# Gate rows of an mLSTM step: chunk sums as the bias of ScalarE's exponentials, and a later split of the last row

## The chip, the cores and the metric

The kernel runs on one core of one Trainium2 chip. The metric is device time in microseconds (us) of one execution. Before the change three executions took 2618.24, 2618.31 and 2608.22 us (median 2618.24).

## What is computed

One layer of a hybrid decoder over 2048 prompt tokens and 8 x 4 sample tokens, width 1024, all in fp32. Cut to its core:

```python
u = rmsnorm(x, g_mix) @ w_in            # q, k, v, input and forget gates, o, conv B, C, h
i = 15 * tanh((ig + b_ig) / 15);  f = log_sigmoid(fg + b_fg)     # 4 heads, one row each
# per chunk, with b the running sum of f and m the carried maximum:
mt      = maximum(b + m, max_s(b_t - b_s + i_s))
w_inter = exp(b + m - mt)               # weight of the carried state, per token
s       = (q k^T) * exp(b_t - b_s + i_s - mt)
h       = (w_inter * q C + s v) / maximum(|den|, exp(-mt))
wk      = exp(b_last - b + i - m_new)   # weight of a key in the new state
x += concat(sigmoid(o) * headnorm(h), short_conv) @ w_out
x += (silu(f @ w_gate) * (f @ w_up)) @ w_down
x += sigmoid(x @ w_pg) * rmsnorm(p @ w_ple)
```

The gate rows of this case are the per-token quantities of `w_inter`, `wk` and `exp(-mt)`: four rows (one a head) of up to 704 tokens.

## The kernel before, in words

The tokens are worked off in three passes, called supers: two of 704 prompt tokens, and one of 640 prompt and 32 sample tokens. A pass does the whole layer for its tokens before the next begins. The large matrix products are done by a scheme of seven products for a 2 x 2 block of operands (P1 to P7); every operand is split into a rounded high part and a low part, and a product is 12 matmuls (4 slices of the contraction, three combinations each: lines 608, 609, 610). Within a pass the input projection is 12 pairs of weight blocks, and its products are numbered s = 0, 1, 2, ..., seven to a pair. After each product an `in_after(s)` function of each engine issues whatever side work is placed at that number. Each engine runs its instructions strictly in the order written; semaphores tie the engines together. There is no planner: the step numbers are the schedule.

Per product, ScalarE rounds a weight block four products ahead of its use (line 1294; in passes 1 and 2 many of these are instead DMAs of stored parts, issued from ScalarE's queue, line 1286), GpSimd makes its low part (line 2688), and VectorE makes the sums of weight blocks (lines 1771 to 1787) and adds up the PSUM results (lines 1824 to 1849). ScalarE empties P1's bank (line 1323) and, at s = 18, the bank of P2 (line 1326), which product s = 21 takes again. VectorE frees the bank that product s = 20 takes with line 1824 at s = 17.

The gate rows run beside this. VectorE at s = 13: running sum and running maximum (`gate_scans`). VectorE at s = 15: `gate_weights`, lines 2101 to 2112, that is R1 = B - M, CS = G - B, W = R1 + carry of the chunk (`mprev`), LF = CS + R1 at the chunk's end. Then it raises `rows_made`. VectorE at s = 17: `gate_parts`, lines 2118 to 2120: R1 is split into a rounded part `R1_high` and a rest, both put in `R1_parts`. ScalarE at s = 18, behind line 1326: `gate_exps`, line 1409, three exponentials over the whole rows, W, LF and EM. TensorE at s = 21 turns the rows into columns, at s = 23 and 25 spreads W over the partitions, and from s = 29 on reads `R1_parts`.

In passes 1 and 2 the previous pass's output tiles y go through the same steps (`Y_STEPS` = 7, 10, 13, 17, 20, 24): TensorE transposes tile t into banks 3 and 4 (line 732), ScalarE, one step later, takes the squares (line 1389), GpSimd the inverse root (lines 2718 to 2720), VectorE scales the tile and frees the banks (line 2042). Tile 3 goes in at s = 17, its squares stand in ScalarE's order at s = 18 behind line 1326, and tile 4 needs its banks at s = 20.

Of the kernel before, what the change touches and what calls it, by code (L numbers as in the profile page):

```python
# [6 lines left out]
ACT = mybir.ActivationFunctionType  # L7
# [4 lines left out]
P = 128  # L12
D = 1024
KC = D // P
NH, DK, DV = 4, 64, 128
# [6 lines left out]
NB_S, NT_S = 8, 4  # L22
# [4 lines left out]
NTILE = 6  # L27
QSCALE = DK ** -0.5
NEG = -1e30
HI = 32  # L30
# [136 lines left out]
def build(nc, x_prompt, x_sample, p_prompt, p_sample, state_C, state_n, state_m, state_conv, g_mix, w_in,  # L167
# [150 lines left out]
    end, duo_raws = {}, []  # L318
# [188 lines left out]
    with ExitStack() as ctx:  # L507
        bank = [ctx.enter_context(nc.psum_tensor(f"bank{b}", [P, 512], F32)) for b in range(8)]

        def sem(name):  # L510
            return ctx.enter_context(nc.semaphore(name))
# [11 lines left out]
        xin_in = [sem(f"xin_in{t}") for t in range(NTILE)]  # L523
        x_sq, x_root = sem("x_sq"), sem("x_root")
        x_stored = [sem(f"x_stored{g}") for g in range(2)]
        rows_g, lf_abs, lf_soft, softcap, rows_made, rows_exp, parts_clear, parts_made = (
            sem(n) for n in ("rows_g", "lf_abs", "lf_soft", "softcap", "rows_made", "rows_exp", "parts_clear", "parts_made"))
        v_ready, staged_q, staged_qw = sem("v_ready"), sem("staged_q"), sem("staged_qw")
        sq_done, root_in, root_done, sigmoided = sem("sq_done"), sem("root_in"), sem("root_done"), sem("sigmoided")
        z_made, conv_made, gated, merged = sem("z_made"), sem("conv_made"), sem("gated"), sem("merged")  # L530
# [35 lines left out]
        def _(pe):  # L566
# [187 lines left out]
            def chunk_scores(q, c):  # L754
                t0, n = q.tiles[c]
                tok = slice(t0, t0 + n)
                sample = c >= q.nch
                mask = (causal_s[:, :, :].rearrange("p b t -> p (b t)") if sample else causal[:, 0:n]).unsqueeze(1)
                pe.wait_ge(parts_made, q.n + 1)
                take(3)  # L760
                nc.tensor.matmul(bank[3][0:n, 0:NH * n].rearrange("p (h t) -> p h t", h=NH), identb[:, 0:n],
                                 mask.to_broadcast([P, NH, n]), start=True, stop=False, skip_group_check=True)
                for h in range(NH):
                    o = bank[3][0:n, h * n:(h + 1) * n]
                    last = nc.tensor.matmul(o, pick[:, h:h + 1].to_broadcast([P, n]), R1_parts[:, tok], start=False, stop=True,
                                            skip_group_check=True)
                filled(("E", q.n, c), 3, last)
                pe.wait_ge(staged_q, STAGED[(q.n, c)])
                take(4)
                for h in range(NH):  # L770
                    last = nc.tensor.matmul(bank[4][0:n, h * n:(h + 1) * n], q.X[:, 2 + h // 2, tok], qz[:, h, 0:n],
                                            start=True, stop=True)
                filled(("S", q.n, c), 4, last)
                take(5)
                for j in range(PAIRS):
                    last = nc.tensor.transpose(bank[5][0:n, j * P:(j + 1) * P], q.X[:, 2 + j, tok], ident[:, :])
                filled(("K", q.n, c), 5, last)
                take(7)
                for h in range(NH):
                    last = nc.tensor.transpose(bank[7][0:n, h * P:(h + 1) * P], q.X[:, 4 + h, tok], ident[:, :])  # L780
                filled(("V", q.n, c), 7, last)
# [86 lines left out]
                    filled(("lf", q.n, b), bk, last)  # L868

            def gate_columns(q):  # L870
                pe.wait_ge(rows_exp, 3 * (q.n + 1))
                take(5)
                for r, row in enumerate((CS, LF, EM)):
                    for t, (t0, n) in enumerate(q.tiles):
                        col = (r * NTILE + t) * NH
                        last = nc.tensor.transpose(bank[5][0:n, col:col + NH], row[0:NH, t0:t0 + n], ident[0:NH, 0:NH])
                filled(("columns", q.n), 5, last)
# [190 lines left out]
        def _(sp):  # L1068
# [84 lines left out]

            def sample_states_in():
                sp.wait_ge(*written[("columns", 2)])
                sp.wait_ge(parts_made, 3)
                for j in range(PAIRS):
                    sp.dma_start(Cs[:, j, :, 0:DV], state_C[0, :, 2 * j:2 * j + 2].rearrange("b hh d e -> (hh d) b e"))\
                        .then_inc(states_in, 16)
# [102 lines left out]
        def _(act):  # L1262
# [142 lines left out]

            def gate_exps(q):
                act.wait_ge(rows_made, q.n + 1)
                for row, src, scale in ((EM, M, -1.0), (W, W, 1.0), (LF, LF, 1.0)):
                    nc.scalar.activation(row[0:NH, 0:q.T], src[0:NH, 0:q.T], ACT.Exp, scale=scale).then_inc(rows_exp, 1)

            def chunk_exps(q, c):
                n = q.tiles[c][1]
# [31 lines left out]
            def rows_split_out():  # L1444
                act.wait_ge(*written["rows"])
                act.wait_ge(*written[("columns", 2)])
                act.wait_ge(parts_made, 3)
# [28 lines left out]
            def in_after(q):  # L1476
                def after(s):
# [5 lines left out]
                        y_squares(supers[q.n - 1], Y_STEPS.index(s - 1), (3, 4))  # L1483
                    if s == 9:
                        gate_soft(q)
                    if s == 18:
                        gate_exps(q)
                    if s == 27 and q.sample:
                        rows_split_out()
# [239 lines left out]
        def _(dve):  # L1729
# [368 lines left out]
            def gate_weights(q):  # L2098
# [1 line left out]
                dve.wait_ge(parts_clear, NTILE * (q.n + 1))  # L2100
                link(nc.vector.tensor_tensor(R1[0:NH, 0:T], B[0:NH, 0:T], M[0:NH, 0:T], sub))
                link(nc.vector.tensor_tensor(CS[0:NH, 0:T], G[0:NH, 0:T], B[0:NH, 0:T], sub))
                whole = TP // P * P
                spans = [(0, whole, P, 0)]
                spans.append((TP, T, NT_S, NTILE) if q.sample else (whole, TP, TP - whole, q.nch - 1))
                for a, z, n, m0 in spans:
                    k = (z - a) // n
                    r1 = R1[0:NH, a:z].rearrange("p (c n) -> p c n", n=n)
                    link(nc.vector.tensor_tensor(W[0:NH, a:z].rearrange("p (c n) -> p c n", n=n), r1,
                                                 mprev[:, m0:m0 + k].unsqueeze(2).to_broadcast([NH, k, n]), add))  # L2110
                    end = R1[0:NH, a + n - 1:z:n].unsqueeze(2).to_broadcast([NH, k, n])
                    link(nc.vector.tensor_tensor(LF[0:NH, a:z].rearrange("p (c n) -> p c n", n=n),
                                                 CS[0:NH, a:z].rearrange("p (c n) -> p c n", n=n), end, add))
                dve.sem_inc(rows_made, 1)

            def gate_parts(q):
                T = q.T
                link(nc.vector.tensor_copy(R1_high[0:NH, 0:T], R1[0:NH, 0:T]))
                link(nc.vector.tensor_tensor(R1_parts[0:NH, 0:T], R1[0:NH, 0:T], R1_high[0:NH, 0:T], sub))
                nc.vector.tensor_copy(R1_parts[HI:HI + NH, 0:T], R1_high[0:NH, 0:T]).then_inc(parts_made, 1)  # L2120

            def gate_columns(q):
                n = q.tiles[5][1]
# [133 lines left out]
            def in_after(q):  # L2257
                def after(s):
# [24 lines left out]
                    if s == 15:  # L2283
                        if q.sample:
                            sample_scans(q)
                        gate_weights(q)
                    if s == 17:
                        gate_parts(q)
                    if s == 22:
                        gate_columns(q)  # L2290
# [628 lines left out]
```

## Time and profile before

| what | value |
|---|---|
| runs shown | 2618.24, 2618.31, 2608.22 us |
| span of the profiled execution | 2611.0 us |
| PE (TensorE) busy | 2487.7 us, 95% |
| VectorE / ScalarE / GpSimd busy | 1491.2 / 906.9 / 1050.4 us |
| mean granted TensorE clock | 0.984 |

The profile's span, from first to last instruction, is 2611.0 us. The time of that very execution is not given apart from it; the runs' median lies 7.2 us above the span. PE is the matmul side of TensorE, PEld its weight loads, DVE VectorE, ACT ScalarE, POOL GpSimd; a "q" behind the name is that engine's instruction queue. Times in timelines count from the start of the span. A busy engine that waits for nothing sets the pace; here that is PE, so what matters is where PE stands idle and who ends that wait.

### The profile page before, as it was taken

What the parts mean: (1) busy time and instruction counts of PE and PEld (TensorE: products, weight loads), DVE (VectorE), ACT (ScalarE), POOL (GpSimd) and SP (SyncE); (2) the same over time, 40 slices, a digit from 0 to 9 for tenths busy, and PEclk for the clock granted to TensorE, in tenths of its full rate; (3) what the DMA queues carried; (4) which work ended last, traced back from release to release, by engine and by line L of the source; (5) the groups of instructions that cost most, each with busy time, mean ns of one, the idle gap of its engine ahead of it and who ended that gap; (6) DMA issues with size and microseconds to landing.
All of it is one profiled execution on the core that took longest, in us unless ns stands there. A gap on an engine that the chain in (4) does not pass through costs nothing.

```text
span 2611.0 us, 41191 instructions
## 1 busy us (share of the span) xinstructions
PE 2487.7 (95%) x15829; PEld 2430.8 (93%) x15829; DVE 1491.2 (57%) x2287; ACT 906.9 (35%) x1688; POOL 1050.4 (40%) x864
## 2 busy tenths in 40 slices
PE   8898888999999999999999999999999999999998
PEld 7898788999999998999999999998899999999997
DVE  7667887665555683466643333468357664333355
ACT  5344453343334543334322121354134432212133
POOL 5666655576666342222332122333223232312233
PEclk8999899999999999999999999999999999999999
DMA  5656635576566746575556545575557555565545
GB/s 187 211 176 227 219 134 186 185 275 225 207 229 226 234 147 205 162 236 178 193 167 202 170 150 174 178 235 180 175 172 243 184 191 170 194 201 162 170 145 172
DMA packets 285046, 501.04 MB, mean 192 GB/s; under 512 B 18427, under 2 KB 182612, under 8 KB 284342
## 3 DMA queue, kind: packets, MB, share of 16 engines
q1 hardware_dynamic: 212182, 273.59, 31.1%
q10 hardware_dynamic: 72672, 224.82, 26.3%
q8 instruction: 129, 2.11, 0.3%
q14 instruction: 63, 0.52, 0.1%
HBM read 374.70 MB, written 123.65 MB: 191 GB/s over the span
## 4 chain that ended last, share of the span: by engine, by line
PE 72%; DVE 8%; DMA 4%; issue 3%; POOL 2%; ACT 1%; DVEq 0%; POOLq 0%; ACTq 0%; SPq 0%
PE bank L608 23%; PE bank L610 22%; PE bank L609 22%; DMA wring<-weight_parts 2%; POOL wring L2688 1%; DVE qlo L1797 1%; DMA xs<-x_prompt 1%; PE bank L732 1%; DVE ess L2410 1%; PE bank L743 1%; DMA wraw<-w_gate 0%; PE bank L797 0%; PE bank L803 0%; DVE wraw L1787 0%; DMA y_prompt<-y_rows 0%
## 5 line engine op out<-in xcount | busy, mean ns | idle before, releaser
L2688 POOL TENSOR_TENSOR wring<-wraw,wring 128x512 fp32r<-128x512 f32 x531 | 777.1, 1471 | 1214.9 <-ACT wring L1294 1210.5
L608 PE MATMUL bank<-qhi,wring 128*128 128x352 f32 (+1 forms) x3588 | 1172.9, 327 | 74.8 <-DVE u L1908 14.4
L610 PE MATMUL bank<-qhi,wring 128*128 128x352 f32 (+1 forms) x3588 | 1157.5, 323 | 0.0
L609 PE MATMUL bank<-qlo,wring 128*128 128x352 f32 (+1 forms) x3588 | 1155.6, 322 | 0.0
L608 PEld LDWEIGHTS bank<-qhi,wring 128*128 128x128 f32 x3588 | 683.6, 191 | 97.9 <-issue 84.6
L609 PEld LDWEIGHTS bank<-qlo,wring 128*128 128x128 f32 x3588 | 683.4, 190 | 0.0
L610 PEld LDWEIGHTS bank<-qhi,wring 128*128 128x128 f32 x3588 | 681.4, 190 | 0.0
L1294 ACT ACTIVATE wring<-wraw 128x512 fp32r<-128x512 f32 x531 | 331.3, 628 | 721.0 <-PE bank L610 553.5
L608 PE MATMUL bank<-hid,wring 128*128 128x352 f32 (+1 forms) x1056 | 340.6, 323 | 12.5 <-DVE wide L2493 7.4
L610 PE MATMUL bank<-hid,wring 128*128 128x352 f32 (+1 forms) x1056 | 339.3, 321 | 0.0
L609 PE MATMUL bank<-hid,wring 128*128 128x352 f32 (+1 forms) x1056 | 338.3, 320 | 0.0
L2493 DVE TENSOR_TENSOR wide<-wide,bank 128x352 f32<-128x352 f32 (+1 forms) x288 | 147.9, 514 | 293.9 <-PE bank L610 293.9
L608 PEld LDWEIGHTS bank<-hid,wring 128*128 128x128 f32 x1056 | 199.5, 189 | 16.6 <-issue 13.0
L609 PEld LDWEIGHTS bank<-hid,wring 128*128 128x128 f32 x1056 | 200.3, 190 | 0.0
L610 PEld LDWEIGHTS bank<-hid,wring 128*128 128x128 f32 x1056 | 199.3, 189 | 0.0
L1858 DVE TENSOR_TENSOR u<-t,bank 128x352 f32<-128x352 f32 (+1 forms) x84 | 43.1, 514 | 188.9 <-PE bank L610 188.8
L2688 POOL TENSOR_TENSOR wring<-s,wring 128x512 fp32r<-128x512 f32 x74 | 111.2, 1514 | 63.0 <-ACT wring L1294 62.5
L1851 DVE TENSOR_TENSOR u<-t,bank 128x352 f32<-128x352 f32 (+1 forms) x87 | 44.5, 511 | 134.3 <-PE bank L610 105.7
L1576 ACT ACTIVATE hid<-sl 128x704 fp32r<-128x704 f32 (+3 forms) x69 | 52.1, 754 | 188.3 <-DVE sl L1829 180.4
L2427 DVE TENSOR_TENSOR hid<-sl,hid 128x704 fp32r<-128x704 f32 (+3 forms) x69 | 101.7, 1486 | 10.0 <-ACT hid L1576 8.6
L1323 ACT ACTIVATE t<-bank 128x352 f32<-128x352 f32 (+1 forms) x123 | 56.3, 457 | 136.0 <-PE bank L610 136.0
L1294 ACT ACTIVATE wring<-s 128x512 fp32r<-128x512 f32 x74 | 45.7, 628 | 93.1 <-PE bank L610 49.9
(321 smaller groups left out, 2440.4 us busy)
## 6 DMA issues: line engine op xcount, KB each, us to landing
wring<-weight_parts ACTq DMA_DIRECT2D x418, 512.0 KB, 4.5
weight_parts<-wring SPq DMA_DIRECT2D x201, 512.0 KB, 4.0
wraw<-w_down SPq DMA_DIRECT2D x33, 1024.0 KB, 7.0
wraw<-w_in SPq DMA_DIRECT2D x14, 1024.0 KB, 7.0
wraw<-w_gate SPq DMA_DIRECT2D x11, 1024.0 KB, 6.1
wraw<-w_up SPq DMA_DIRECT2D x11, 1024.0 KB, 5.9
wraw<-w_in SPq DMA_DIRECT2D x44, 256.0 KB, 4.8
wraw<-w_gate SPq DMA_DIRECT2D x44, 256.0 KB, 4.1
```

The source lines that it names most:

```text
L608: nc.tensor.matmul(o, hi, mh, start=begins, stop=False, skip_group_check=True)
L609: nc.tensor.matmul(o, hi, ml, start=False, stop=False, skip_group_check=True)
L610: return nc.tensor.matmul(o, lo, mh, start=False, stop=ends, skip_group_check=True)
L732: last = nc.tensor.transpose(bank[bk][0:n, c * P:(c + 1) * P], q.X[:, m * 4 + c, t0:t0 + n], ident[:, :])
L1294: nc.scalar.activation(whi[e % RING][:, :].rearrange("p (k n) -> p k n", k=k), w.src, ACT.Copy).then_inc(hi_done, 1)
L1323: nc.scalar.activation(t1[n % 2][:, 0:q.N], bank[a][:, 0:q.N], ACT.Copy).then_inc(free[a], 1)
L1576: nc.scalar.activation(hid[:, 0, x, blk], sl[:, c, blk], ACT.Copy).then_inc(h_hi, 1)
L1851: nc.vector.tensor_tensor(w2, t, c, add).then_inc(fc, 1)
L1858: nc.vector.tensor_tensor(w3, w2 if first else t, d, add).then_inc(fd, 1)
L2427: nc.vector.tensor_tensor(hid[:, 1, x, blk], sl[:, c, blk], hid[:, 0, x, blk], sub).then_inc(h_lo, 1)
L2493: last = nc.vector.tensor_tensor(x, x, bank[bk][:, 0:q.N], add)
L2688: nc.gpsimd.tensor_tensor(wlo[e % RING][:, :].rearrange(v, k=k), w.src, whi[e % RING][:, :].rearrange(v, k=k), ALU.subtract).then_inc(lo_d ...
```

## The change

The two whole-row additions (W and LF) leave VectorE for the prompt tokens. ScalarE makes each exponential by chunk with the addend as its bias: W = exp(R1 + mprev[chunk]) and LF = exp(CS + R1[chunk end]). That is 12 exponentials of 4 x 128 (the last two of 4 x 64) in passes 0 and 1, and 10 of 4 x 128 with 2 of 4 x 32 in pass 2, in place of two whole-row ones. The two rounded copies of R1 (`R1_high`, `R1_parts[HI]`) go from VectorE to ScalarE as well. VectorE's subtraction for `R1_parts` moves from s = 17 to s = 21 and waits for ScalarE. ScalarE's `gate_exps` moves from s = 18 to s = 17, so that it stands ahead of the emptying of P2's bank (line 1326, in the changed kernel 1327) and of the squares of y tile 3 (line 1389, now 1390).

```diff
             def gate_columns(q):
-                pe.wait_ge(rows_exp, 3 * (q.n + 1))
+                pe.wait_ge(rows_exp, q.n + 1)
...
             def gate_exps(q):
                 act.wait_ge(rows_made, q.n + 1)
-                for row, src, scale in ((EM, M, -1.0), (W, W, 1.0), (LF, LF, 1.0)):
-                    nc.scalar.activation(row[0:NH, 0:q.T], src[0:NH, 0:q.T], ACT.Exp, scale=scale).then_inc(rows_exp, 1)
+                nc.scalar.activation(R1_high[0:NH, 0:q.T], R1[0:NH, 0:q.T], ACT.Copy).then_inc(highs_made, 1)
+                nc.scalar.activation(R1_parts[HI:HI + NH, 0:q.T], R1[0:NH, 0:q.T], ACT.Copy).then_inc(parts_made, 1)
+                nc.scalar.activation(EM[0:NH, 0:q.T], M[0:NH, 0:q.T], ACT.Exp, scale=-1.0)
+                for c, (t0, n) in enumerate(q.tiles[0:q.nch]):
+                    tok, end = slice(t0, t0 + n), slice(t0 + n - 1, t0 + n)
+                    nc.scalar.activation(W[0:NH, tok], R1[0:NH, tok], ACT.Exp, bias=mprev[:, c:c + 1])
+                    last = nc.scalar.activation(LF[0:NH, tok], CS[0:NH, tok], ACT.Exp, bias=R1[0:NH, end])
+                if q.sample:
+                    nc.scalar.activation(W[0:NH, q.TP:q.T], W[0:NH, q.TP:q.T], ACT.Exp)
+                    last = nc.scalar.activation(LF[0:NH, q.TP:q.T], LF[0:NH, q.TP:q.T], ACT.Exp)
+                last.then_inc(rows_exp, 1)
...
-                    if s == 18:
+                    if s == 17:
                         gate_exps(q)
...
             def gate_weights(q):
-                whole = TP // P * P
-                spans = [(0, whole, P, 0)]
-                spans.append((TP, T, NT_S, NTILE) if q.sample else (whole, TP, TP - whole, q.nch - 1))
-                for a, z, n, m0 in spans:
...
+                if q.sample:
...
                 dve.sem_inc(rows_made, 1)
 
             def gate_parts(q):
-                T = q.T
-                link(nc.vector.tensor_copy(R1_high[0:NH, 0:T], R1[0:NH, 0:T]))
-                link(nc.vector.tensor_tensor(R1_parts[0:NH, 0:T], R1[0:NH, 0:T], R1_high[0:NH, 0:T], sub))
-                nc.vector.tensor_copy(R1_parts[HI:HI + NH, 0:T], R1_high[0:NH, 0:T]).then_inc(parts_made, 1)
+                dve.wait_ge(highs_made, q.n + 1)
+                dve.wait_ge(rows_exp, q.n + 1)
+                dve.wait_ge(parts_made, 2 * q.n + 1)
+                nc.vector.tensor_tensor(R1_parts[0:NH, 0:q.T], R1[0:NH, 0:q.T], R1_high[0:NH, 0:q.T], sub).then_inc(parts_made, 1)
...
-                    if s == 17:
+                    if s == 21:
                         gate_parts(q)
```

In the changed kernel the readers of `parts_made` wait for twice the count. Line numbers shift by 1 on ScalarE up to `gate_exps` and by 10 on VectorE.

ScalarE's order in pass 1 around s = 17 and 18, first before the change. `junk` with `y_sums` are the squares of y tile 3, `wide_50<-bank` is the emptying of P2's bank, `R<-R` are the gate rows, and the DMA rows are weight parts for later products.

```order
L1286 DMA wring_76<-weight_parts 128x1024
L1326 ACTIVATE wide_50<-bank 128x352
L1389 ACTIVATE junk,y_sums<-bank 128x512 x2
L1409 ACT_TABLE_LOAD
L1409 ACTIVATE R<-R 4x704 x3
L1286 DMA wring_77<-weight_parts 128x1024
```

And after the change, the same place:

```order
L1409 ACTIVATE R_high<-R 4x704
L1410 ACTIVATE R_parts<-R 4x704
L1411 ACT_TABLE_LOAD
L1411 ACTIVATE R<-R 4x704
L1414 ACTIVATE R<-R,mprev 4x128
L1415 ACTIVATE R<-R 4x128
...
L1287 DMA wring_76<-weight_parts 128x1024
L1327 ACTIVATE wide_50<-bank 128x352
L1390 ACTIVATE junk,y_sums<-bank 128x512 x2
L1287 DMA wring_77<-weight_parts 128x1024
```

One table load and three activations stood behind the bank and the squares; now one table load and fifteen activations stand ahead of them, and of one DMA (`wring_76`) that stood ahead of them all.

VectorE's order in pass 0 from s = 15 to s = 19, before the change. `u_114`, `u_113` and `wide_49` are the sums of PSUM banks, `s` and `wraw` the sums of weight blocks.

```order
L2102 TENSOR_TENSOR R<-R 4x704
L2109 TENSOR_TENSOR R<-R,mprev 4x640
L2112 TENSOR_TENSOR R<-R 4x640
L2109 TENSOR_TENSOR R<-R,mprev 4x64
L2112 TENSOR_TENSOR R<-R 4x64
L1771 TENSOR_TENSOR s_71<-wraw_68 128x512
...
L1824 TENSOR_TENSOR wide_49<-u_114,bank 128x352
L2118 CAST R_high<-R 4x704
L2119 TENSOR_TENSOR R_parts<-R,R_high 4x704
L2120 COPY R_parts<-R_high 4x704
L1779 TENSOR_TENSOR s_72<-s_71,wraw_68 128x512
```

And after the change, to s = 21:

```order
L2112 TENSOR_TENSOR R<-R 4x704
L1781 TENSOR_TENSOR s_71<-wraw_68 128x512
L1793 TENSOR_TENSOR wraw_68<-wraw_68 128x4x128
L1857 TENSOR_TENSOR u_113<-t_0_111,bank 128x352
L1859 TENSOR_TENSOR u_114<-u_114,bank 128x352
L1834 TENSOR_TENSOR wide_49<-u_114,bank 128x352
L1789 TENSOR_TENSOR s_72<-s_71,wraw_68 128x512
L1834 TENSOR_TENSOR wide_49<-u_114,bank 128x352
L1834 TENSOR_TENSOR wide_49<-u_113,bank 128x352
L2127 TENSOR_TENSOR R_parts<-R,R_high 4x704
```

Four additions are gone from ahead of the first `wide_49` result of s = 17, two casts are gone, and one subtraction stands four steps later.

## Rows read from the trace of the kernel before

**Rows 1.** The page: chain that ended last; a group: busy, mean ns | idle before.

```profile
PE 72%; DVE 8%; DMA 4%; issue 3%; POOL 2%; ACT 1%; DVEq 0%; POOLq 0%; ACTq 0%; SPq 0%
...
L2688 POOL TENSOR_TENSOR wring<-wraw,wring 128x512 fp32r<-128x512 f32 x531 | 777.1, 1471 | 1214.9 <-ACT wring L1294 1210.5
```

**Rows 2.** Timeline, PE, pass 0: start, duration, instruction, [idle before, who ended it].

```profile
86.44 0.63 PE L608 MATMUL bank<-qhi,wring 128*128 128x352 f32 x1 [6.63 <-DVE wide L1824]
...
90.09 0.49 PE L608 MATMUL bank<-qhi,wring 128*128 128x352 f32 x1
...
92.36 0.32 PE L608 MATMUL bank<-qhi,wring 128*128 128x352 f32 x1
```

**Rows 3.** Timeline, VectorE, pass 0, s = 15 to 17.

```profile
78.13 1.87 DVE L2102 TENSOR_TENSOR R<-R 4x704 f32<-4x704 f32 x1
80.03 1.77 DVE L2109 TENSOR_TENSOR R<-R,mprev 4x640 f32<-4x640 f32 x1
81.83 0.81 DVE L2112 TENSOR_TENSOR R<-R 4x640 f32<-4x640 f32 x1
82.68 0.21 DVE L2109 TENSOR_TENSOR R<-R,mprev 4x64 f32<-4x64 f32 x1
...
83.39 0.69 DVE L1771 TENSOR_TENSOR s<-wraw 128x512 f32<-128x512 f32 x1 [0.24 <-DVE R L2112]
...
85.77 0.52 DVE L1824 TENSOR_TENSOR wide<-u,bank 128x352 f32<-128x352 f32 x1
```

**Rows 4.** Timeline, ScalarE, pass 0, s = 18.

```profile
85.45 0.45 ACT L1326 ACTIVATE wide<-bank 128x352 f32<-128x352 f32 x1
85.92 1.28 ACT L1409 ACT_TABLE_LOAD   x1
87.21 2.15 ACT L1409 ACTIVATE R<-R 4x704 f32<-4x704 f32 x3
```

**Rows 5.** Line 1418 (four exponentials with a bias): ns min/median/max, first and last start.

```profile
L1418 ACT ACTIVATE expE<-bank,cols x4: 359/368/376, 114.9 to 115.7; 128x128 f32<-128x128 f32 x4
```

**Rows 6.** PE by stretch: us, PE busy (matmuls), granted clock, DMA share, GB/s.

```profile
86.40:89.90 3.50, 3.46 (x12) 0.50 0.52 210
...
408.50:411.90 3.40, 3.40 (x14) 0.62 0.32 112
...
1824.40:1827.80 3.40, 2.56 (x16) 1.00 0.98 347
```

**Rows 7.** Waits of PE from 404 to 410 us: total, times, longest.

```profile
PE bank L608 <- DVE u L1851: 3.7, 1, 3.7
```

**Rows 8.** Timeline, VectorE, pass 1.

```profile
978.55 0.88 DVE L2102 TENSOR_TENSOR R<-R 4x704 f32<-4x704 f32 x1
...
985.83 1.41 DVE L2042 SCALAR_TENSOR_TENSOR y_rows<-bank,y_roots,gain_row 128x512 f32<-128x512 f32 x2
```

**Rows 9.** Timeline, ScalarE, pass 1, s = 18.

```profile
981.75 0.47 ACT L1326 ACTIVATE wide<-bank 128x352 f32<-128x352 f32 x1 [6.00 <-PE bank L610]
...
983.31 0.20 ACT L1389 ACTIVATION_READ_ACCUMULATOR junk<-bank 128x1 f32 x1
```

**Rows 10.** Timeline, GpSimd, pass 1, root of y tile 2.

```profile
975.12 0.20 POOL L2718 TENSOR_TENSOR y_roots<-y_sums 128x1 f32<-128x1 f32 x1 [3.13 <-ACTq L1392]
...
975.68 0.54 POOL L2720 TENSOR_TENSOR y_roots<-y_roots,neg_half 128x1 f32<-128x1 f32 x1
```

**Rows 11.** Timeline, PE, pass 1, end of s = 20 and y tile 4.

```profile
985.43 0.32 PE L610 MATMUL bank<-qhi,wring 128*128 128x352 f32 x1
986.64 1.31 PE L732 MATMUL bank<-ident,wide 128*128 128x128 f32 x8 [0.89 <-DVE y_rows L2042]
```

**Rows 12.** Timeline, VectorE, pass 2.

```profile
1819.52 0.85 DVE L2102 TENSOR_TENSOR R<-R 4x672 f32<-4x672 f32 x1
```

**Rows 13.** Timeline, PE, pass 2, start of s = 20 and y tile 4.

```profile
1824.40 0.39 PE L608 MATMUL bank<-qhi,wring 128*128 128x336 f32 x1 [1.62 <-DVE wide L1824]
...
1827.33 1.32 PE L732 MATMUL bank<-ident,wide 128*128 128x128 f32 x8 [0.84 <-DVE y_rows L2042]
```

More of the change, by code:

```diff
@@ L525, in build @@
         x_stored = [sem(f"x_stored{g}") for g in range(2)]
-        rows_g, lf_abs, lf_soft, softcap, rows_made, rows_exp, parts_clear, parts_made = (
-            sem(n) for n in ("rows_g", "lf_abs", "lf_soft", "softcap", "rows_made", "rows_exp", "parts_clear", "parts_made"))
+        rows_g, lf_abs, lf_soft, softcap, rows_made, rows_exp, parts_clear, parts_made, highs_made = (
+            sem(n) for n in ("rows_g", "lf_abs", "lf_soft", "softcap", "rows_made", "rows_exp", "parts_clear", "parts_made",
+                             "highs_made"))
         v_ready, staged_q, staged_qw = sem("v_ready"), sem("staged_q"), sem("staged_qw")
@@ L758, in chunk_scores @@
                 mask = (causal_s[:, :, :].rearrange("p b t -> p (b t)") if sample else causal[:, 0:n]).unsqueeze(1)
-                pe.wait_ge(parts_made, q.n + 1)
+                pe.wait_ge(parts_made, 2 * (q.n + 1))
                 take(3)
@@ L1155, in sample_states_in @@
                 sp.wait_ge(*written[("columns", 2)])
-                sp.wait_ge(parts_made, 3)
+                sp.wait_ge(parts_made, 2 * 3)
                 for j in range(PAIRS):
@@ L1446, in rows_split_out @@
                 act.wait_ge(*written[("columns", 2)])
-                act.wait_ge(parts_made, 3)
+                act.wait_ge(parts_made, 2 * 3)
                 nc.scalar.activation(tails[:, :, 0:2 * NB_S], bank[6][:, 0:64].rearrange("p (x r) -> p x r", x=4), ACT.Copy)\
@@ L2102, in gate_weights @@
                 link(nc.vector.tensor_tensor(CS[0:NH, 0:T], G[0:NH, 0:T], B[0:NH, 0:T], sub))
-                whole = TP // P * P
-                spans = [(0, whole, P, 0)]
-                spans.append((TP, T, NT_S, NTILE) if q.sample else (whole, TP, TP - whole, q.nch - 1))
-                for a, z, n, m0 in spans:
[L2107 to L2113, printed above, removed]
+                if q.sample:
+                    by_batch = "p (b t) -> p b t"
+                    r1 = R1[0:NH, TP:T].rearrange(by_batch, t=NT_S)
+                    link(nc.vector.tensor_tensor(W[0:NH, TP:T].rearrange(by_batch, t=NT_S), r1,
+                                                 mprev[:, NTILE:].unsqueeze(2).to_broadcast([NH, NB_S, NT_S]), add))
+                    link(nc.vector.tensor_tensor(LF[0:NH, TP:T].rearrange(by_batch, t=NT_S),
+                                                 CS[0:NH, TP:T].rearrange(by_batch, t=NT_S),
+                                                 r1[:, :, NT_S - 1:].to_broadcast([NH, NB_S, NT_S]), add))
                 dve.sem_inc(rows_made, 1)
             def gate_parts(q):
-                T = q.T
-                link(nc.vector.tensor_copy(R1_high[0:NH, 0:T], R1[0:NH, 0:T]))
-                link(nc.vector.tensor_tensor(R1_parts[0:NH, 0:T], R1[0:NH, 0:T], R1_high[0:NH, 0:T], sub))
-                nc.vector.tensor_copy(R1_parts[HI:HI + NH, 0:T], R1_high[0:NH, 0:T]).then_inc(parts_made, 1)
+                dve.wait_ge(highs_made, q.n + 1)
+                dve.wait_ge(rows_exp, q.n + 1)
+                dve.wait_ge(parts_made, 2 * q.n + 1)
+                nc.vector.tensor_tensor(R1_parts[0:NH, 0:q.T], R1[0:NH, 0:q.T], R1_high[0:NH, 0:q.T], sub).then_inc(parts_made, 1)
             def gate_columns(q):
```

## The prediction, made before the changed kernel ran

> **What bounds the kernel now.** I read the page first. TensorE is busy 95% of the span (the small table above) and holds 72% of the chain that ended last, ScalarE only 1% [rows 1]. So the time of VectorE and ScalarE costs nothing in itself; it counts only where TensorE stands waiting for it. The change touches one place in each of the three passes, products s = 15 to 21 of the input projection, so I read the timeline of each engine there and looked for TensorE's idle stretches and who ended them.
>
> Pass 0: TensorE waits 6.63 us before product s = 20 [rows 2]. What ends the wait is VectorE's line 1824, which starts at 85.77 [rows 3]. Followed back, VectorE has no gap ahead of it but 0.24 us: the gate rows are what it was busy with. Afterwards the granted clock is 0.50 [rows 6] and a matmul starts every 0.29 us (12 from 86.44 to about 89.96) where it later does so every 0.16; it is back at full rate a little before 92.36 [rows 2]. Of these 5.5 us, half, about 2.8 us, is loss by the clock.
>
> Pass 1: no wait on the gate rows. The only idle stretch is 0.89 us, before y tile 4 at 986.64, ended by VectorE's line 2042 of tile 3 [rows 11]. The chain is: bank of P2 emptied at 981.75, when TensorE had filled it (ScalarE idle 6.00 us before), then the squares, up to 983.51 [rows 9], then GpSimd's root, then line 2042 at 985.83 [rows 8].
>
> Pass 2: 1.62 us on line 1824 before s = 20, and 0.84 us before y tile 4 [rows 13].
>
> **What VectorE loses.** In pass 0 the four additions run from 80.03 to 83.39, of which the last 0.24 is the wait for their own end, and a like one stays: 3.1 us [rows 3]. All of it lies on the chain that ends TensorE's wait. In pass 1 the same additions are in no wait. In pass 2 the two large ones go, 0.8 us each by the undisturbed row of the pair in [rows 3], so 1.6 us, which is the whole wait of 1.62 before s = 20. The two casts behind line 1824 go too, and the subtraction moves to s = 21; nothing of TensorE waits for `R1_parts` before s = 29, so both are worth nothing directly. The subtraction's new wait on ScalarE holds VectorE's queue behind it: the sum of weights and the results of pair 3. By then ScalarE has finished in every pass by the sums below, so I take 0; without that cover it would cost what ScalarE is late.
>
> **What ScalarE gains, and where.** From the raising of `rows_made` on, it now does: two copies of 4x704, one table load, one exponential of 4x704, 12 small ones with a bias. The whole-row forms: three of line 1409 take 2.15 us, so 0.69 from start to start [rows 4], if the last takes 0.77. The load 1.28. The small ones are not in the trace at four partitions; the nearest row is line 1418, 128 elements with a bias, 0.368 us each, 0.27 from start to start [rows 5]. Bounds: no less than 0.12 us each, if the time went by elements alone (0.69 x 128/704); no more than 0.37, if nothing overlapped. I take 0.26 for 128 and 0.2 for 64, the nearest row. Sum: 2 x 0.69 + 1.33 + 0.69 + 10 x 0.26 + 2 x 0.2 + 0.1 for the end = 6.5 us; bounds 4.9 and 7.8. Of these only the 2.15 + 1.28 us at s = 18 were there before, and behind the bank's emptying and the squares, in no one's way.
>
> The Trainium skill weighs this directly. Its page "ScalarE: Activation LUTs", under what the ACTIVATE instruction costs, says that a bias given by a pointer adds about 93 ns, 280 ns + 0.833 ns per element in all, of which neighbours overlap by about 93 ns. An estimate by that page is 0.29 us per small exponential, 0.3 to 0.4 us more in each pass. The same page puts a switch of tables at the load of 1283 ns and a drain of about 1380 ns. The trace agrees with the first (0.368 us for one) and not with the drain: the load begins at 85.92 as line 1326 ends at 85.90, and the exponentials start at 87.21, 1.29 us later [rows 4]. With the drain each pass would be some 1.4 us worse. The sum goes by the rows.
>
> **Pass 0.** `rows_made` comes at 80.05, the end of line 2102 (80.00) and a semaphore. Line 1824 ends 3.1 us earlier, 83.2, and TensorE starts s = 20 at 83.3, which needs 3.5 us at the low clock, so to 86.8. ScalarE ends at 80.1 + 6.5 = 86.6, rounds one weight block (0.5) and empties P2's bank at about 87.1 to 87.55. Product s = 21 takes this bank: it starts at 87.7, where before it started at 90.0. Gain 2.3 us. The wait removed is thus partly replaced by one on ScalarE. Before, the first 6 matmuls of s = 21 still ran at the low clock (0.13 us each, 0.8); now that time is probably over. I take -2.7. Weights are no limit: the block rounded at s = 18 is for s = 22, and its low part, 1.5 us on GpSimd [rows 1], is ready at 88.7; s = 21 takes 1.9 us (12 x 0.16) and its columns stand ahead of s = 22, so the need is at 89.6 or later; the columns want the exponentials (86.6) at 89.6 too.
>
> **Pass 1.** `rows_made` at 979.43 [rows 8]. ScalarE ends at 979.5 + 6.5 = 986.0, not at the 981.75 when the bank was ready. From there the chain of before: emptying and squares 1.76 us [rows 9], GpSimd 1.1 us by the undisturbed root [rows 10] and 0.1 to begin, line 2042's first half 0.73, 0.1 to TensorE: 989.9. Before it was 986.64. So +3.25 us, and TensorE's wait is 0.89 + 3.25 = 4.1 us. After its wait of 3.7 us elsewhere the clock fell to 0.62 over the next 3.4 us [rows 6, 7]; it did not fall after the 1.62 us of pass 2. The same fall costs about 0.5 x 3.4 = 1.7 us. Pass 1: +4.95.
>
> **Pass 2.** `rows_made` at about 1820.8: line 2102 ends at 1820.37 [rows 12], and two additions of the sample's columns follow, 0.2 each as the small one in [rows 3]. ScalarE 6.3 us (rows of 672, the last two small ones 32 wide): 1827.1. Chain of 3.85 us as above: 1830.95, against 1827.33 [rows 13]: +3.6. TensorE no longer waits before s = 20 and so stands idle from 1824.9 to 1830.95, 6 us, near the 6.63 of pass 0; clock loss between 1.7 and 2.8, I take 2.3. Pass 2: +5.9.
>
> **Sum.** -2.7 + 4.95 + 5.9 = +8.2 us. On the profiled span 2611.0 gives 2619.2; on the runs' median, which lies 7.2 above it, 2626.4. Everything behind these places runs by TensorE's pace, so I let nothing absorb it.
>
> **Rivals.** (1) The small exponentials are cheap, 0.12 us. ScalarE then ends 1.6 us sooner in each pass: pass 0 gains 1.6 more and the clock's 0.8 (-4.7); pass 1 loses 1.6 and waits only 2.5 us, where the clock may hold; pass 2 loses 2.0 and 1.7 by the clock. Sum about +0.5, 2619. If the clock also holds in pass 2 and is not lowered in pass 0, -3: 2615, which is the other side, faster. It decides at 0.12 to 0.15 us for one. For it: the cost by elements of long rows. Against: line 1418. (2) The chain of the y tiles is longer: small exponentials 0.37 us (+1.3 in each of three passes), GpSimd's root a microsecond longer than 1.1, as in pass 1, where 2.3 us lie between the squares' end and line 2042 [rows 8, 9] (+1 twice), and the clock low for twice as long in passes 1 and 2 (+1.5). 8.2 + 3.9 + 2 + 1.5 = about +16, 2634. For it: the root of before did take that long, perhaps beside VectorE's work; against: VectorE then has less to do. (3) The delay is taken up further on, by a wait that comes from a DMA or from VectorE at its own pace; then only pass 0 counts, -2.7, 2615.5. Against it: TensorE is busy 95% of the span, so little of its idle time is left to take it up. (4) The change does what it wants: waits before s = 20 vanish with the clock's fall, -3.1 - 2.8 in pass 0, -1.6 in pass 2, and the squares are not late: -7.5, 2611. It would need ScalarE to do 16 instructions in the 2.3 us between 979.45 and 981.75 [rows 8, 9].
>
> **Chances.** Forecast (+4 to +13) 0.62; rival 1: 0.13; rival 2: 0.13; rival 3: 0.08; rival 4: 0.04. Within 0.5% (13 us) is about what a measurement of this kernel can tell from none. The runs of before differ by 10 us among themselves, so the range goes a little wider than the cases: 2612 to 2635; the forecast's own is 2620 to 2632. Faster by over 0.5%: only rival 4 with luck, 0.03. Slower by over 0.5%: most of rival 2 and the upper end of the forecast, 0.17. Within: 0.80.
>
> **What would show it.** In the changed profile: ScalarE's group from the first copy to the last small exponential 6.5 us long in pass 0; TensorE waits before s = 20 in pass 0 of 3.5 us, before s = 21 a wait that ends on line 1327; before y tile 4 waits of about 4 us in pass 1 and 6 us in pass 2, ended by VectorE's line for y; low clock behind both, and a span of about 2619. It is wrong if the small exponentials start every 0.15 us or less, if the waits before tile 4 stay near 0.9, or if a new wait shows at s = 22 to 25 (weights late).

## The result and the profile after

The changed kernel takes 2625.44 us (median of 6 runs, 2622.05 to 2631.33), the kernel before 2615.16 us over its then 6 runs. The ratio of the changed kernel to the one before is 1.0053, with an interval of 1.004 to 1.0065. It is slower, by 10 us by the medians and 14 us by the ratio. Run again beside further runs of the kernel before (median 2613.7 us), the changed kernel took 2622.98 us, ratio 1.0036 (1.0022 to 1.0049). So the two measurements say 0.53% and 0.36%, which is 9 to 14 us. Every kernel below was timed beside further runs of the kernel before, whose median was 2610.74 to 2613.7 us, so the ratios can be compared better than the times.

The page of the changed kernel, with its span, the busy time by engine, and the chain that ended last:

```profile
span 2626.0 us, 41214 instructions
PE 2495.0 (95%) x15829; PEld 2435.3 (93%) x15829; DVE 1480.1 (56%) x2271; ACT 917.0 (35%) x1724; POOL 1051.8 (40%) x864
...
PE 73%; DVE 7%; DMA 4%; issue 3%; POOL 2%; ACT 1%; DVEq 0%; POOLq 0%; ACTq 0%; SPq 0%
```

VectorE has lost 11 us of work and ScalarE has gained 10, as intended. Neither shows in the shares of the chain; compare [rows 1]. The story is in TensorE's waits. The waits of PE follow, two in pass 0, then one in pass 1 and one in pass 2 (total, times, longest):

```profile
PE bank L609 <- DVE wide L1834: 4.4, 1, 4.4
...
PE bank L609 <- ACT wide L1327: 0.3, 1, 0.3
...
PE bank L733 <- DVE y_rows L2052: 4.8, 1, 4.8
...
PE bank L733 <- DVE y_rows L2052: 6.6, 1, 6.6
```

In pass 0 the wait before s = 20 fell from 6.63 us [rows 2] to 4.4, with a small new one for P2's bank behind it. In pass 1 the wait before y tile 4 grew from 0.89 [rows 11] to 4.8, in pass 2 from 0.84 [rows 13] to 6.6, where the 1.62 before s = 20 is gone.

ScalarE in pass 1, a timeline as in [rows 9] (start, duration, instruction, idle before and who ended it):

```profile
977.61 0.79 ACT L1409 ACTIVATE R_high<-R 4x704 fp32r<-4x704 f32 x1 [3.79 <-DVEq L2121]
978.43 0.79 ACT L1410 ACTIVATE R_parts<-R 4x704 fp32r<-4x704 f32 x1
979.24 1.28 ACT L1411 ACT_TABLE_LOAD   x1
980.53 0.79 ACT L1411 ACTIVATE R<-R 4x704 f32<-4x704 f32 x1
981.23 0.39 ACT L1414 ACTIVATE R<-R,mprev 4x128 f32<-4x128 f32 x1
981.52 0.39 ACT L1415 ACTIVATE R<-R 4x128 f32<-4x128 f32 x1
...
984.63 0.44 ACT L1327 ACTIVATE wide<-bank 128x352 f32<-128x352 f32 x1
984.98 0.57 ACT L1390 ACTIVATE junk<-bank 128x512 bf16<-128x512 f32 x1
...
986.16 0.19 ACT L1390 ACTIVATION_READ_ACCUMULATOR junk<-bank 128x1 f32 x1
```

From 977.61 to 984.63 ScalarE does the gate group, 7.0 us. Line 1327, the emptying of P2's bank, follows without a gap: it was kept by the group, where before it had been kept by TensorE [rows 9]. Then the squares. Behind them, on GpSimd, VectorE and TensorE, three timelines of the same kernel:

```profile
987.02 0.54 POOL L2727 TENSOR_TENSOR y_roots<-y_roots,neg_half 128x1 f32<-128x1 f32 x1
...
987.66 1.41 DVE L2052 SCALAR_TENSOR_TENSOR y_rows<-bank,y_roots,gain_row 128x512 f32<-128x512 f32 x2 [5.38 <-POOL y_roots L2727]
...
988.47 1.97 PE L733 MATMUL bank<-ident,wide 128*128 128x128 f32 x8 [4.83 <-DVE y_rows L2052]
```

From the end of ScalarE's group to TensorE's start it is 988.47 - 984.63 = 3.84 us. VectorE itself stands idle 5.38 us in this chain: the engine named as the releaser of TensorE's wait is not its cause.

The granted clock (third number) behind the three waits, of PE by stretch, to be read beside [rows 6]:

```profile
81.60:85.10 3.50, 3.50 (x12) 0.50 0.80 278
...
988.40:991.80 3.40, 3.33 (x14) 0.50 1.00 396
...
1838.20:1841.60 3.40, 3.30 (x14) 0.50 1.01 401
```

After all three waits the engine runs at half its clock (1.2 GHz and not 2.4) for at least 3.4 us. In passes 1 and 2 the mean over the 3.4 us after that is still 0.68 and 0.66.

All kernels here issue the same 15829 matmuls, so the k-th matmul of one can be compared with the k-th of another. I took the time between a pair of matmuls around each place (in the kernel before from 76.1 to 100.0, 970.1 to 1005.1, and 1815.1 to 1856.1 us) in each profile. This holds the waits and the clock's loss of the place, and leaves out how the rest of that execution went.

| kernel | pass 0 | pass 1 | pass 2 | sum, us against before |
|---|---|---|---|---|
| changed kernel | -2.0 | +6.05 | +6.4 | +10.4 |
| changed kernel, again | -1.8 | +6.2 | +5.1 | +9.5 |

The first profile's span is 15 us longer than that of the kernel before. The 4.5 us not in this table lie spread over the rest: -2.9 us ahead of pass 0's place, then +3.0, +2.8 and +1.6 behind the three places. An unchanged kernel differs there as well: the runs of the kernel before take 2602.75 to 2621.56 us, and in the second profile of the changed kernel the +2.8 is -0.9.

### The profile page after: what moved, and what is told of

It is laid out like the page before. It is cut to its first block, busy times and chain, and to the rows that moved or that the text cites. A ratio compares the mean times of both kernels' runs of the same rounds, so it can differ in the third digit from the quotient of the medians.

```text
span 2626.0 us, 41214 instructions
## 1 busy us (share of the span) xinstructions
PE 2495.0 (95%) x15829; PEld 2435.3 (93%) x15829; DVE 1480.1 (56%) x2271; ACT 917.0 (35%) x1724; POOL 1051.8 (40%) x864
## 4 chain that ended last, share of the span: by engine, by line
PE 73%; DVE 7%; DMA 4%; issue 3%; POOL 2%; ACT 1%; DVEq 0%; POOLq 0%; ACTq 0%; SPq 0%
PE bank L609 23%; PE bank L611 22%; PE bank L610 22%; DMA wring<-weight_parts 2%; DVE qlo L1807 1%; POOL wring L2695 1%; DMA xs<-x_prompt 1%; PE bank L733 1%; DVE ess L2417 1%; PE bank L744 1%; DMA wraw<-w_gate 0%; PE bank L798 0%; PE bank L804 0%; DVE wraw L1797 0%; PE bank L722 0%
```

## The experiments

**Group back at s = 18.**

```diff
-                    if s == 17:
+                    if s == 18:
                         gate_exps(q)
```

> The changed kernel with one thing undone: ScalarE's gate group (copies, table load, 13 to 15 exponentials) back at s = 18, behind the emptying of P2's bank and the squares of y tile 3. Theory A (the loss is the 7.0 us of ScalarE standing ahead of the squares of y tile 3, in passes 1 and 2): TensorE's waits before y tile 4 fall from 4.8 and 6.6 us to under 1; in their place it waits for the columns behind s = 21, some 0.5 us in passes 0 and 1 and about 1 us in pass 2; the low clock behind tile 4 is gone; the relief of pass 0 stays (wait of about 4.4 us before s = 20, not 6.6). Time 2612 to 2614, about 12 us under the changed kernel and 1 to 3 under the kernel before. Rival B (the loss lies in the small exponentials wherever they stand, since the columns need them): the waits move to the columns in full, 3 us or more each, and the time stays at 2620 or above.

Measured: 2612.93 us, ratio to the kernel before 1.0011 (1.0 to 1.0022). Waits of PE in passes 1 and 2:

```profile
PE bank L877 <- ACT R L1415: 1.9, 1, 1.9
...
PE bank L877 <- ACT R L1418: 1.7, 1, 1.7
```

No wait before tile 4 is left, and neither is the slow stretch behind it: the three places give -2.0, +1.0, +0.8. One step number undoes 10 us of the places. That is theory A. But the waits for the columns are 1.9 and 1.7 us, where I expected 0.5 and 1: the group now begins behind the squares and takes its 7.0 us from there, and rival B is right to that extent. Behind the 1.9 us in pass 1 the clock stayed at 1.00 over 3.4 us; behind the 1.7 us in pass 2 it was 0.63, and this is why pass 2 loses 0.8 us although its waits are 0.7 us shorter than in the kernel before.

**The move alone, on the kernel before.**

```diff
-                    if s == 18:
+                    if s == 17:
                         gate_exps(q)
```

> The kernel before with one thing done: ScalarE's three whole-row exponentials at s = 17 in place of s = 18, ahead of P2's bank and the squares; additions and casts stay on VectorE. Theory A (what counts is how long ScalarE's group is after the rows are made): here it is 2.15 us, since the table load stands ahead of the wait, so tile 4 comes 1.1 us later in pass 1 and 1.2 in pass 2; waits there 2.0 us each, clock mostly not lowered; pass 0 unchanged. Time 2 to 4 us over the kernel before, 2617 to 2619. Rival C (the place is what costs, not the length): waits before tile 4 of 4 us and more as in the changed kernel, 2622 or above.

Measured: 2615.18 us, ratio 1.0011 (0.9995 to 1.0026), not to be told from no change. The waits before tile 4 were 1.9 us in each of passes 1 and 2, as worked out from the length of the group; so at s = 17 it is the group's length that sets the wait, and rival C falls. The new place alone costs 1 us a pass, the length added to it the rest. The three places give +0.2, +2.4, +2.5, where the waits alone account for 1.0 each. The rest is the clock, which I had not expected to fall behind so short a wait. PE behind the wait in pass 1 and in pass 2:

```profile
985.30:988.70 3.40, 3.40 (x18) 0.74 0.99 377
...
1828.90:1832.30 3.40, 3.40 (x17) 0.67 0.95 381
```

**The copies behind the squares.** The two rounded copies leave the group at s = 17 and go to s = 18, behind the squares.

```diff
             def gate_exps(q):
                 act.wait_ge(rows_made, q.n + 1)
-                nc.scalar.activation(R1_high[0:NH, 0:q.T], R1[0:NH, 0:q.T], ACT.Copy).then_inc(highs_made, 1)
-                nc.scalar.activation(R1_parts[HI:HI + NH, 0:q.T], R1[0:NH, 0:q.T], ACT.Copy).then_inc(parts_made, 1)
...
+            def gate_copies(q):
+                nc.scalar.activation(R1_high[0:NH, 0:q.T], R1[0:NH, 0:q.T], ACT.Copy).then_inc(highs_made, 1)
+                nc.scalar.activation(R1_parts[HI:HI + NH, 0:q.T], R1[0:NH, 0:q.T], ACT.Copy).then_inc(parts_made, 1)
...
                     if s == 17:
                         gate_exps(q)
+                    if s == 18:
+                        gate_copies(q)
```

> The changed kernel with ScalarE's two rounded copies taken out of the group at s = 17 and put at s = 18, behind P2's bank and the squares. Theory A: the group ahead is 1.6 us shorter, so the waits before tile 4 are 3.2 and 5.0 us and not 4.8 and 6.6; with that 3.2 us of time are won, and up to 2 more if the clock is low for a shorter time: 2620 to 2622. Rival C (place, not length): the waits and the time stay, 2625.

Measured: 2613.02 us, ratio 1.0004 (0.999 to 1.0018), where 2620 to 2622 us were expected. Waits before tile 4 in passes 1 and 2, and then ScalarE's timeline in pass 1:

```profile
PE bank L733 <- DVE y_rows L2056: 1.9, 1, 1.9
...
PE bank L733 <- DVE y_rows L2056: 3.7, 1, 3.7
...
969.00 1.28 ACT L1409 ACT_TABLE_LOAD   x1 [1.69 <-PE bank L611]
971.11 0.79 ACT L1409 ACTIVATE R<-R 4x704 f32<-4x704 f32 x1 [0.82 <-DVEq L2125]
...
975.21 0.44 ACT L1327 ACTIVATE wide<-bank 128x352 f32<-128x352 f32 x1
```

Both waits are 2.9 us shorter, not the 1.6 expected. The reason stands in the timeline: with no copy in front, the table load is done at 970.28, while ScalarE still waits for the rows. From the rows on only 4.1 us are left (971.11 to 975.21) of the 7.0. I had counted the load's 1.3 us as fixed; the copies had kept it behind the wait. Three places: -3.2, +0.8, +3.3. In pass 1 the clock stayed at full rate behind the wait of 1.9 us, in pass 2 it fell behind the 3.7:

```profile
979.00:982.40 3.40, 3.35 (x23) 1.00 1.01 398
...
1819.70:1823.10 3.40, 3.40 (x14) 0.50 0.99 396
```

**Only the order in the group.** Group at s = 17, exponentials first, copies last.

```diff
                 act.wait_ge(rows_made, q.n + 1)
-                nc.scalar.activation(R1_high[0:NH, 0:q.T], R1[0:NH, 0:q.T], ACT.Copy).then_inc(highs_made, 1)
-                nc.scalar.activation(R1_parts[HI:HI + NH, 0:q.T], R1[0:NH, 0:q.T], ACT.Copy).then_inc(parts_made, 1)
...
                 last.then_inc(rows_exp, 1)
+                nc.scalar.activation(R1_high[0:NH, 0:q.T], R1[0:NH, 0:q.T], ACT.Copy).then_inc(highs_made, 1)
+                nc.scalar.activation(R1_parts[HI:HI + NH, 0:q.T], R1[0:NH, 0:q.T], ACT.Copy).then_inc(parts_made, 1)
```

> The changed kernel, group still at s = 17, only the order within it altered: exponentials first, the two rounded copies last. Theory A' (a table load that stands first in the group is done while ScalarE waits for the rows, one behind the copies is not): of the 7.0 us only the load's 1.3 us go, the copies still stand ahead of the squares; waits before tile 4 of 3.5 and 5.3 us, time 3 to 4 us under the changed kernel, some 7 over the kernel before. Rival: the load costs nothing either way, waits stay 4.8 and 6.6 and the time that of the changed kernel.

Measured: 2616.03 us, ratio 1.002 (1.0007 to 1.0032). Waits before tile 4: 3.6 and 5.3 us, against 3.5 and 5.3 expected. The load's 1.3 us are thus shown apart from the copies' 1.6 to 1.7, which are the difference to the run before. Three places: -3.3, +4.0, +4.3.

**Tile 4 one product later**, in the changed kernel.

```diff
-Y_STEPS = (7, 10, 13, 17, 20, 24)
+Y_STEPS = (7, 10, 13, 17, 21, 24)
```

> The changed kernel with y tile 4 transposed one product later (s = 21 in place of 20; its squares, root and scaling move along). Theory A: if y tile 4 is all that waits for the late squares, TensorE does product s = 21 (1.9 us) during the wait: the wait ahead of tile 4 falls to about 2.9 and 4.7 us, a wait of some 0 to 0.3 us before s = 21 for P2's bank shows, and the time falls by 4 to 6 us with part of the clock's loss, to 2620. Rival D (P2's bank, emptied late, is the limit as well): the wait moves to s = 21, ended by ScalarE's line 1327, and the time stays within 2 us of 2625.

Measured: 2616.91 us, ratio 1.0029 (1.0017 to 1.004). Waits of PE in pass 1 (two) and pass 2 (two):

```profile
PE bank L609 <- ACT wide L1327: 1.6, 1, 1.6
...
PE bank L733 <- DVE y_rows L2052: 1.1, 1, 1.1
...
PE bank L609 <- ACT wide L1327: 3.3, 1, 3.3
...
PE bank L733 <- DVE y_rows L2052: 0.7, 1, 0.7
```

Together 2.7 and 4.0 us in place of 4.8 and 6.6. Both theories are half right: the product moved ahead of the wait covers its 2 us, but the first thing missing is now P2's bank, which stands behind the same group. Three places: -2.4, +3.35, +5.7.

**The casts alone, on the kernel before.** Copies by ScalarE behind its three exponentials at s = 18, subtraction at s = 21, the additions left on VectorE.

```diff
                     nc.scalar.activation(row[0:NH, 0:q.T], src[0:NH, 0:q.T], ACT.Exp, scale=scale).then_inc(rows_exp, 1)
+                nc.scalar.activation(R1_high[0:NH, 0:q.T], R1[0:NH, 0:q.T], ACT.Copy).then_inc(highs_made, 1)
+                nc.scalar.activation(R1_parts[HI:HI + NH, 0:q.T], R1[0:NH, 0:q.T], ACT.Copy).then_inc(parts_made, 1)
...
-                link(nc.vector.tensor_copy(R1_high[0:NH, 0:T], R1[0:NH, 0:T]))
...
-                    if s == 17:
+                    if s == 21:
                         gate_parts(q)
```

> The kernel before with the casts' part of the change alone: the two rounded copies made by ScalarE behind its three whole-row exponentials at s = 18, the subtraction at s = 21; additions stay on VectorE. Theory A: nothing of TensorE waits for these, so no wait changes: 6.6 us before s = 20 in pass 0, 0.9 and 0.8 us before tile 4, 1.6 us before s = 20 in pass 2. Time that of the kernel before within 2 us. Rival: VectorE, relieved of 1 to 2 us behind line 1824, or ScalarE, 1.6 us later with its weight blocks, changes a wait by more than 1 us.

Measured: 2610.46 us, ratio 1.0 (0.9986 to 1.0014). The waits before s = 20 stayed (6.8 and 1.6 us), but those before tile 4, 0.9 and 0.8 in the kernel before, are gone: without the casts VectorE is sooner with tile 3, and in pass 1 so is GpSimd's root. In the kernel before, two steps of this root (lines 2719 and 2720) took 0.83 and 0.82 us in pass 1, while VectorE's casts ran; here they take 0.19 and 0.54, and the root 1.1 us in place of 2.1. In pass 2 the root took 1.1 us already in the kernel before, so there it is VectorE alone. The three places give +0.2, -1.0, -1.3. So the casts are worth 1 us a pass where tiles are written, which I had put at nothing; the clock time alone cannot show it.

**Both remedies.** Group at s = 18, and in it the copies last.

> The changed kernel with two things altered: ScalarE's group back at s = 18, behind P2's bank and the squares, and within the group the two rounded copies behind the last small exponential. Theory A: ScalarE's work ahead of the squares is nil, and the columns wait only for load, 0.7 and 3.4 us, that is 1.6 us less than with the copies in front, where TensorE waited 1.9 and 1.7 us for the columns; so all waits named stay under 0.5 us, while pass 0 keeps the 2.2 us and pass 2 the 1.6 us that VectorE's relief brings. Sum against the kernel before: -1.7 (pass 0), -0.7 (pass 1), -2.3 (pass 2), about -5 us or 0.2%, under the kernel before by an interval that may exclude 1. Rival B (the small exponentials cost wherever they stand): the columns' waits stay near 1.7 us, and the time is that of the kernel before.

Measured: 2608.98 us, ratio 0.9996 (0.9982 to 1.0009). This missed. The waits for the columns are gone (0.3 and 0), but TensorE now waits before the spreading at s = 23, in pass 1 and in pass 2:

```profile
PE bank L884 <- DVE cols L2134: 0.8, 1, 0.8
...
PE bank L884 <- DVE cols L2134: 1.0, 1, 1.0
```

VectorE's columns are queued behind the scaling of tile 4, whose squares stand on ScalarE behind the copies. Three places: -2.5, +2.0, +0.5. A low clock adds some 1.6 us to pass 1 and 1.9 to pass 2: it was 0.61 and 0.78 over the 3.4 us behind these waits, short as they are. This profile is also of the slowest of the kernel's 12 executions (2620.21 us), so it shows the cause of the new wait but not what the kernel loses in most of them. It is a third place where the length of one group is handed on.

**The group spread out.** Exponentials at s = 18, copies at s = 22 behind the squares of tile 4, subtraction at s = 23; and the same with the exponentials at s = 17 in pass 0, where no y tile stands behind them. The second kernel's edits on the changed kernel, beside the `gate_copies` shown above:

```diff
-                    if s == 17:
+                    if s == (18 if q.n else 17):
                         gate_exps(q)
+                    if s == 22:
+                        gate_copies(q)
...
-                    if s == 21:
-                        gate_parts(q)
                     if s == 22:
                         gate_columns(q)
+                    if s == 23:
+                        gate_parts(q)
```

> The changed kernel with ScalarE's group spread: load and exponentials at s = 18 behind P2's bank and the squares, the two rounded copies at s = 22 behind the squares of tile 4, VectorE's subtraction at s = 23. Theory A: with the copies directly behind the exponentials the squares of tile 4 were late, and TensorE's next wait (0.8 and 1.0 us, before the spreading at s = 23) ended on VectorE's columns, queued behind tile 4's scaling. Here these squares come 1.6 us sooner, so that wait is gone and no other is over 0.5 us in passes 1 and 2 but the 1.1 to 1.4 of before at the first scores. In the three stretches against before: -2 to -2.5 (pass 0), -0.5 to -1 (pass 1), -2 to -2.5 (pass 2), in all -5 us or 0.2%. Rival: the copies at s = 22 delay ScalarE's weight blocks or bank of s = 25, and a wait of over 1 us shows there.

> As the run before it, with the exponentials at s = 17 in pass 0 alone, where no y tile stands behind them. Theory A: P2's bank comes in time there now (load done ahead of the rows, 4.1 us of exponentials), the wait for the columns in pass 0 is nil, so pass 0 gains up to 1 us more than with s = 18 (-3 against -2); passes 1 and 2 alike. Time 0 to 1 us under the run before it, not to be told apart from it by the clock alone.

Measured: 2608.17 us, ratio 0.9976 (0.9966 to 0.9986), and 2605.71 us, ratio 0.997 (0.9956 to 0.9983). Both beat the kernel before, by some 6 and 8 us. The three places give -3.3, -0.6, -2.3 for the first and -3.2, -0.7, -2.3 for the second. Passes 1 and 2 are as expected; pass 0 gave 3.3 us where 2 to 2.5 were expected. Against the second kernel pass 0 gains nothing by s = 17; that expectation missed, and the two are one result. What is left in the second, pass 0 and pass 1:

```profile
PE bank L609 <- DVE wide L1838: 4.3, 1, 4.3
PE bank L609 <- POOL wring L2699: 0.8, 1, 0.8
...
PE bank L892 <- DVE R L2146: 0.4, 1, 0.4
PE bank L798 <- DVE kw L2164: 0.4, 1, 0.4
PE bank L877 <- ACT R L1413: 0.3, 1, 0.3
```

The wait of 0.8 us for GpSimd's low part stands at 40.97 us, ahead of every instruction that was changed, so it is no consequence of the change. The 4.3 us before s = 20 in pass 0 are what is left.

**The changed kernel again**, unaltered, for the size of the loss.

> The changed kernel once more, beside the runs of the kernel before on the same chip, for the size: theory A has 10.5 us in the three stretches (a first profile: -2.0, +6.05, +6.4), so 0.4%; if the ratio is again 1.005 (13 us), something outside of the three stretches costs 3 us.

Measured: 2622.98 us, ratio 1.0036; its waits are those of the first profile to 0.1 us (4.4, 4.8, 6.6). The places' sum is +9.5 us against 9.4 by the ratio. For the 3 us more of the first measurement no place was found, and its interval reaches down to 10.5 us.

## Why the prediction came out, point by point

- **What bounds, and the place of the loss: right.** TensorE's waits before y tile 4, ended by VectorE's line in name and caused by ScalarE's group ahead of the squares. The run with the group back at s = 18 shows it: these waits fall to under 0.1 us, the places' sum goes from +10.4 to -0.2 us, and the ratio from 1.0053 (or 1.0036) to 1.0011.
- **ScalarE's group: 6.5 us predicted, 7.0 measured.** Two terms were too small. The copies start 0.82 and 0.81 us apart (977.61, 978.43, 979.24), not 0.69: of 0.79 us each, they overlap neither each other nor the load. The small exponentials start every 0.29 us (981.23, 981.52), not 0.26. Here the Trainium skill's page "ScalarE: Activation LUTs", under "What ACT_TABLE_LOAD costs", was nearer than my row: its estimate was 0.29, and 0.39 us for one is what its 280 ns + 0.833 ns per element gives. Of the drain that the same page adds to a switch of tables, this trace again shows nothing: the load begins at 979.24, as the copy ends at 979.22, and the next activation starts at 980.53. A rival sat at 0.12 us for a small exponential; it is out.
- **The chain behind the group: 3.85 us predicted, 3.84 measured.** The parts as listed in the prediction add up to 3.79. GpSimd's root took 1.1 us as assumed, so this part of rival 2 is out.
- **Pass 1: +4.95 predicted, +6.05 and +6.2 measured.** The wait is 4.8 us and not 4.1: the group's 0.5, and 0.2 by which TensorE came to it sooner. The clock takes 2.1 us (6.05 less the 3.94 by which the wait grew), and not 1.7. The row behind the 1.7, a clock of 0.62 over 3.4 us [rows 6], is worth 0.38 x 3.4 = 1.3 us; here the clock was 0.50 over the first 3.4 us and 0.68 over the next.
- **Pass 2: +5.9 predicted, +6.4 and +5.1 measured.** The wait before s = 20 went, as said; 6.6 us before tile 4, where I had 6. The two profiles differ by the clock: 0.50 and 0.60 over the 3.4 us behind the same wait.
- **Pass 0: -2.7 predicted, -2.0 and -1.8 measured.** The step that was mis-sized is the 3.1 us of additions taken as pure gain. The wait fell by 2.2 us only: 2.4 on VectorE, less 0.2 by which TensorE came to it sooner. The weight sum that now comes directly behind the gate rows took 1.44 us, where it had taken 0.69 [rows 3]. GpSimd in pass 0 of the kernel before, then VectorE and GpSimd in the changed kernel:

```profile
77.69 3.44 POOL L2688 TENSOR_TENSOR wring<-wraw,wring 128x512 fp32r<-128x512 f32 x2 [1.37 <-ACT wring L1294]
...
75.26 3.42 POOL L2695 TENSOR_TENSOR wring<-wraw,wring 128x512 fp32r<-128x512 f32 x2 [1.37 <-ACT wring L1295]
...
77.80 1.44 DVE L1781 TENSOR_TENSOR s<-wraw 128x512 f32<-128x512 f32 x1 [0.24 <-DVE R L2112]
79.27 0.69 DVE L1793 TENSOR_TENSOR wraw<-wraw 128x512 f32<-128x512 f32 x1
...
80.93 0.52 DVE L1834 TENSOR_TENSOR wide<-u,bank 128x352 f32<-128x352 f32 x1
```

  The same kind of instruction takes either time in one kernel, as the two additions of 1.77 and 0.81 us in [rows 3] hint, and what it meets when it takes the long one is GpSimd's work on the low parts of the weights. In the kernel before GpSimd works from 77.69 to 81.13: the rows of VectorE that start in that time, at 78.13 and 80.03, are the long ones, and the like addition at 81.83 takes 0.81. In the changed kernel GpSimd works from 75.26 to 78.68: the sum at 77.80 is long, the one at 79.27 is not. In the whole trace of the kernel before, 41 of VectorE's sums of 128x512 have nothing of GpSimd beside them, and they take 0.68 to 0.69 us; of the other 123, 72 take over 0.8. So the long addition that was removed had been stretched by GpSimd, and its successor moved into the same stretch. This is read from the traces; no run moved GpSimd's work. The wait for P2's bank was predicted (0.9 us) and seen (0.3).
- **The casts at nothing: not quite.** Alone they give about -1 us in each of passes 1 and 2. In the changed kernel this is covered by the late squares.
- **What I did not see** is that the load could have been free. In the kernel before, too, it stood ahead of the wait in ScalarE's order; putting the copies first gave that away. 1.3 of the 7.0 us are this.
- **The sum: +8.2 predicted; +10.4 and +9.5 in the places, 9 to 14 by the ratios.** The parts of ScalarE's length that were too small, the clock, and pass 0's smaller gain make up the difference to the places; all three lie on the same side. The time came out closer than the sum, 2625.44 us against 2626.4, and that is luck: the forecast was added to 2618.24, the median of three runs of the kernel before, which over six runs was 2615.16. Slower by over 0.5% was given a chance of 0.17; the two measurements, 0.53% and 0.36%, lie on either side of that line.
- **Two slips in the working** do not move the forecast. Rival 1's pass 0 is -2.7 - 1.6 - 0.8 = -5.1, not -4.7, so its sum is near zero. A matmul every 0.29 us in place of every 0.16 loses 45% and not half, so the clock's part in pass 0 of the kernel before was 2.5 us rather than 2.8.

## What to carry to other kernels

An engine with 35% load can still set the time: what counts is how long one unbroken group on it stands ahead of something that must be done before a third engine gets its buffer back. Before work is moved to the idle engine, list what is queued behind the new place, and sum the group with its start-to-start times, small instructions with a bias at their fixed cost. Put a table load first, ahead of the wait, and whatever has late readers last. Here that order by itself took the loss from 0.4 or 0.5% to 0.2%; with the group also behind the bank and the squares, and the copies four products later, it became a gain of 0.2 to 0.3%.

## What the runs showed of the hardware

- A table load of 1.28 us costs nothing when it stands first behind an engine's last work and ahead of a semaphore wait; behind two copies it costs its full length (waits before tile 4 of 3.6 and 4.8 us with and without this order).
- Behind waits of 1.7 to 1.9 us the granted clock fell in three cases (to 0.74, 0.67 and 0.63 over 3.4 us) and stayed at 1.00 in two. Behind the waits of 0.8 and 1.0 us before the spreading it fell to 0.61 and 0.78. Behind waits of 3.6 us and more before tile 4 it was lowered in every profile. A short wait can therefore cost nothing more or over a microsecond more, and these runs do not show which it will be.
- An exponential of 4 x 128 takes 0.39 us and one starts every 0.29 us; the whole row of 4 x 704 takes 0.79. Six chunks by one instruction each cost 1.7 us where the row cost 0.7.
- Some instructions of VectorE and GpSimd take longer beside each other. A VectorE sum of 128x512 took 0.68 to 0.69 us in all 41 cases with no GpSimd work beside it, and up to 1.87 with it. Two steps of GpSimd's root took 0.83 and 0.82 us beside VectorE's casts, and 0.19 and 0.54 with the casts gone.
